# Hybrid decoder layer on eight cores: the input norm's mean squares from a token-major copy of x

### What is the reference?

```python
def rmsnorm(x, g):
    xf = x.astype(jnp.float32)
    y = xf * lax.rsqrt(jnp.mean(xf * xf, axis=-1, keepdims=True) + RMS_EPS)
    return (y * g.astype(jnp.float32)).astype(x.dtype)

def hybrid_layer(x, p_i, attend, g_pre, w_in, ...):
    h = rmsnorm(x, g_pre)                      # this norm is what the change touches
    qa, ka, va, fa, za, qb, kb, vb, zb, ga, gb = jnp.split(h @ w_in, cuts, axis=-1)
    logf = log_sigmoid(fa + b_f)
    o_a, o_b, state = attend(...)              # forgetting attention, dilated attention
    u_a = (o_a * silu(za)) @ w_br_a ; u_b = (o_b * silu(zb)) @ w_br_b
    x = x + rmsnorm((sigmoid(ga) * u_a + sigmoid(gb) * u_b) @ w_out, g_post)
    return x + sigmoid(x @ w_ple_gate) * rmsnorm(p_i @ w_ple, g_ple), state
```

### What does the change do?

The sum over channels no longer goes through GpSimd and TensorE. A second copy of x, with tokens on partitions, is loaded in four blocks of 128 tokens and a block of two, and ScalarE squares each with a row sum. The load stands on SyncE's queue after weight tile 1 and before tile 2. `g_pre` and the forget weights become one transfer, `const` is issued after the fourth chunk instead of first, and ScalarE and VectorE take the first chunk before the forget weights. ScalarE's order is now: all chunks, tile 1, the five squares, tile 2, and then the loop over `SCHED`, which begins with emptying the banks of "f". VectorE takes the roots and tile 2 ahead of its loop.

```diff
-SCHED = ["f", "KA0", "ms", "rs", "VA0", ...
+SCHED = ["f", "KA0", "rs", "VA0", ...
@@ sync: loads
-            for n in range(1, TILES):
+            load(1)
+            for k in range(KB):
+                sp.dma_start(x_tok[k][:, :], A["x_tok"][k * P:(k + 1) * P, :]).then_inc(s_xt[k], 16)
+            sp.dma_start(x_last[:, :], A["x_tok"][SEQ:NT, :]).then_inc(S["xt"], 16)
+            for n in range(2, TILES):
                 load(n)
@@ gpsimd
-            for c in range(1, DC):
-                pool.wait_ge(S["sq"], c + 1)
-                if c > 1:
-                    pool.wait_ge(S["acc"], c - 1)
-                G.tensor_tensor(sq_sum[:, :], sq_sum[:, :], sq[c % 2][:, :], ALU.add).then_inc(S["acc"], 1)
+            pool.wait_ge(s_x[DC - 1], 16)
             pool.dma_start(mask[:, :], A["mask"]).then_inc(S["core"], 16)
             pool.dma_start(tables[:, :], A["tables"]).then_inc(S["table"], 16)
             pool.wait_ge(S["hl"], DC)
-            pool.wait_ge(S["ms"], 1)
+            pool.wait_ge(S["sq"], KB + 1)
@@ tensor
-            def mean_squares():
-                pe.wait_ge(S["const"], 16)
-                pe.wait_ge(S["acc"], DC - 1)
-                b = open_turn("ms")
-                for i, c0 in enumerate((0, P, 2 * P, 3 * P, NT - P)):
-                    ins = mm(b[:, i:i + 1], sq_sum[:, c0:c0 + P], ones[:, 0:1], start=True, stop=True)
-                ins.then_inc(S["use"], 1)
@@ scalar
-            act.dma_start(g_pre[:, :], A["g_pre"]).then_inc(S["g"], 16)
-            act.dma_start(wf_raw[:, :, :], A["wf"]).then_inc(S["wf"], 16)
-            act.dma_start(const[:, :], A["const"]).then_inc(S["const"], 16)
+            act.dma_start(first[:, :], A["first"]).then_inc(S["g"], 16)
...
-            act.wait_ge(S["wf"], 16)
-            af(wf_hi[:, :, :], wf_raw[:, :, :], ACT.Copy).then_inc(S["wfh"], 1)
             for c in range(DC):
                 act.wait_ge(s_x[c], 16)
                 af(h_hi[:, c, :], xT[:, c, :], ACT.Copy, scale=g_pre[:, c:c + 1]).then_inc(S["hh"], 1)
                 if c == 0:
+                    af(wf_hi[:, :, :], wf_raw, ACT.Copy).then_inc(S["wfh"], 1)
                     hi_part(0)
-                if c > 2:
-                    act.wait_ge(S["acc"], c - 2)
-                af(sq[c % 2][:, :] if c else sq_sum[:, :], xT[:, c, :], ACT.Square).then_inc(S["sq"], 1)
-            for n in range(1, AHEAD):
-                hi_part(n)
+                if c == 3:
+                    act.dma_start(const[:, :], A["const"]).then_inc(S["const"], 16)
+            hi_part(1)
+            for k in range(KB):
+                act.wait_ge(s_xt[k], 16)
+                af(x_tok[k][:, :], x_tok[k][:, :], ACT.Square, accum_out=ms[:, k:k + 1]).then_inc(S["sq"], 1)
+            act.wait_ge(S["warm"], 2)
+            act.wait_ge(S["xt"], 16)
+            af(x_last[:, :], x_last[:, :], ACT.Square, accum_out=ms[0:NT - SEQ, KB:KB + 1]).then_inc(S["sq"], 1)
+            hi_part(2)
@@ vector
+            V.memset(ms[:, KB:KB + 1], float(D)).then_inc(S["warm"], 1)
...
+            lo_part(1)
             dve.wait_ge(S["pt"], 16)
             dve.wait_ge(S["const"], 16)
...
-            for n in range(1, AHEAD):
-                lo_part(n)
             def roots():
-                b = turned(dve, "ms")
-                used(V.tensor_scalar(ms[:, :], b[:, 0:KB + 1], 1.0 / D, EPS, ALU.mult, ALU.add), "ms")
...
+                dve.wait_ge(S["sq"], KB + 1)
+                link(V.tensor_scalar(ms[:, :], ms[:, :], 1.0 / D, EPS, ALU.mult, ALU.add))
                 inverse_root(ms[:, :], rs[:, :], rt[:, :], S["root"])
...
+            roots()
+            lo_part(2)
             for s in SCHED:
```

More of the change, by code:

```diff
@@ L74 @@
 GRP = 512
-SCHED = ["f", "KA0", "ms", "rs", "VA0", "QA", "KA1", "vtA0", "tQA", "VA1", "sA0", "QB", "vtA1", "pA0", "KA2", "oA0", "sA1", "VA2", "QZ",
+SCHED = ["f", "KA0", "rs", "VA0", "QA", "KA1", "vtA0", "tQA", "VA1", "sA0", "QB", "vtA1", "pA0", "KA2", "oA0", "sA1", "VA2", "QZ",
          "pA1", "vtA2", "KA3", "oA1", "sA2", "VA3", "zA", "pA2", "vtA3", "tQB", "KB0", "oA2", "sA3", "tz", "VB0", "gen", "G0", "pA3", "qbc",
@@ L212, in build @@
         sel = lambda p, n: const[0:n, C_SEL + p * P:C_SEL + (p + 1) * P]
-        g_pre = sb("g_pre", [P, DC])
+        first = sb("first", [P, DC + DC * AH])
+        g_pre, wf_raw = first[:, 0:DC], first[:, DC:].rearrange("p (c h) -> p c h", h=AH)
         rs_bc = sb("rs_bc", [P, NT])
@@ L225, in build @@
         kvO_tok = sb("kvO_tok", [OWN, 2 * BO])
-        vA_tok, vB_tok = sb("vA_tok", [P, AP_, KB, P]), sb("vB_tok", [P, BP, KB, P])
+        vA_tok = sb("vA_tok", [P, AP_, KB, P])
+        x_last = sb("x_last", [NT - SEQ, D])
+        cursor[0] -= 4 * D
+        vB_tok = sb("vB_tok", [P, BP, KB, P])
         vN_tok = sb("vN_tok", [P, BP, P])
@@ L242, in build @@
         bf = sb("bf", [AH, 1])
-        wf_raw, wf_hi, wf_lo = sb("wf_raw", [P, DC, AH]), sb("wf_hi", [P, DC, AH], F32R), sb("wf_lo", [P, DC, AH], F32R)
+        wf_hi, wf_lo = sb("wf_hi", [P, DC, AH], F32R), sb("wf_lo", [P, DC, AH], F32R)
         ms, rs, rt = sb("ms", [P, KB + 1]), sb("rs", [P, KB + 1]), sb("rt", [P, KB + 1])
@@ L257, in build @@
         xT = sb("xT", [P, DC, NT])
-        sq = [sb(f"sq{i}", [P, NT]) for i in range(2)]
-        sq_sum = sb("sq_sum", [P, NT])
+        x_tok = [sb(f"x_tok{i}", [P, D]) for i in range(KB)]
         start_end = cursor[0]
@@ L301, in build @@
         names = ("const small core table xo g idx pt wf gather lf bufs gend toep gpost "
-                 "sq acc ms root rsbc hh hl wfh wfl relb zero idxr genc "
+                 "xt sq root rsbc hh hl wfh wfl relb zero idxr genc "
                  "job tile hi lo_v lo_p use score mx ex pn fx fe fu fl logf negc far "
@@ L307, in build @@
         s_x = [sem(f"s_xin{c}") for c in range(DC)]
+        s_xt = [sem(f"s_xtok{c}") for c in range(KB)]
         s_w = [sem(f"s_w{i}") for i in range(RING)]
@@ L543, in bias_products, with inverse_roots @@
                 ins.then_inc(S["use"], 1)
-            def mean_squares():
+            def inverse_roots():
                 pe.wait_ge(S["const"], 16)
-                pe.wait_ge(S["acc"], DC - 1)
-                b = open_turn("ms")
-                for i, c0 in enumerate((0, P, 2 * P, 3 * P, NT - P)):
-                    ins = mm(b[:, i:i + 1], sq_sum[:, c0:c0 + P], ones[:, 0:1], start=True, stop=True)
-                ins.then_inc(S["use"], 1)
-            def inverse_roots():
                 pe.wait_ge(S["root"], 1)
@@ L560, in inverse_roots @@
                 spread(b1[:, P:2 * P], rs[:, 3:4])
-                mm(b1[:, 2 * P:2 * P + 2], rs[:, 4:5].to_broadcast([P, P]), ident[:, P - 2:P], start=True, stop=True).then_inc(S["score"], 1)
+                mm(b1[:, 2 * P:2 * P + 2], rs[0:NT - SEQ, KB:KB + 1].to_broadcast([NT - SEQ, P]), ident[0:NT - SEQ, 0:NT - SEQ], start=True, stop=True).then_inc(S["score"], 1)
             def first_projections():
@@ L728, in _ @@
                     pass
-                elif s == "ms":
-                    mean_squares()
                 elif s == "gen":
@@ L1032, in _ @@
             V.memset(st_a[:, :], 0.0).then_inc(S["warm"], 1)
+            V.memset(ms[:, KB:KB + 1], float(D)).then_inc(S["warm"], 1)
             dve.wait_ge(S["g"], 16)
-            dve.wait_ge(S["wfh"], 1)
-            V.tensor_tensor(wf_lo[:, :, :], wf_raw[:, :, :], wf_hi[:, :, :].bitcast(F32), ALU.subtract).then_inc(S["wfl"], 1)
             for c in range(DC):
@@ L1039, in _ @@
                 if c == 0:
+                    dve.wait_ge(S["wfh"], 1)
+                    V.tensor_tensor(wf_lo[:, :, :], wf_raw, wf_hi[:, :, :].bitcast(F32), ALU.subtract).then_inc(S["wfl"], 1)
                     lo_part(0)
+            lo_part(1)
             dve.wait_ge(S["pt"], 16)
@@ L1046, in _ @@
             V.tensor_copy(idx[:, :], idx_f[:, :]).then_inc(S["idxr"], 1)
-            for n in range(1, AHEAD):
-                lo_part(n)
             def roots():
-                b = turned(dve, "ms")
-                used(V.tensor_scalar(ms[:, :], b[:, 0:KB + 1], 1.0 / D, EPS, ALU.mult, ALU.add), "ms")
-                moved(dve, "ms")
-                link(V.memset(st_a[:, 0:1], 0.0))
-                V.memset(st_a[:, 1:2], 0.0).then_inc(S["ms"], 1)
+                dve.wait_ge(S["sq"], KB + 1)
+                link(V.tensor_scalar(ms[:, :], ms[:, :], 1.0 / D, EPS, ALU.mult, ALU.add))
                 inverse_root(ms[:, :], rs[:, :], rt[:, :], S["root"])
@@ L1254, in _ @@
                         low_own("tm1")
-                if s == "ms":
-                    roots()
-                elif s == "rs":
+                if s == "rs":
                     roots_out()
@@ L1386 @@
         "w": weight_tiles(w_in, x["w_br_a"][0], x["w_br_b"][0], x["w_out"][0], x["w_ple"][0], x["w_ple_gate"][0]),
-        "wf": np.ascontiguousarray(w_in[:, COL_F:COL_F + AH].reshape(DC, P, AH).transpose(1, 0, 2)),
-        "g_pre": np.ascontiguousarray(x["g_pre"][0].reshape(DC, P).T),
```

(3 more changed lines are left out.)

### What does the profiler show before the change?

One profiled execution on the slowest core, in us unless ns is written; L12 is line 12 of the kernel. 1 busy time (PEld: TensorE's weight loads), 2 busy tenths in 40 slices (PEclk: granted clock), 3 DMA queues, 4 the chain that ended last, 5 costly groups with the idle time before them and its releaser, 6 DMA issues.

```text
span 288.5 us, 3671 instructions; the slowest of 8 cores (272.8 to 288.5 us)
## 1 busy us (share of the span) xinstructions
PE 245.5 (85%) x1382; PEld 182.0 (63%) x1382; DVE 164.2 (57%) x279; ACT 127.5 (44%) x189; POOL 86.6 (30%) x73
## 2 busy tenths in 40 slices
PE   0699799599999997999999299999699990995693
PEld 0478779348788776885997299756654550553451
DVE  0599778966236155213552744499604862869871
ACT  3675097035145246037523414348151814566350
POOL 3494815012034012031846900003300301108521
PEclk9999999859999998999999968888658885688587
DMA  6995698257538727602999266455601399698690
GB/s 175 261 321 183 164 279 220 87 153 264 130 109 227 212 80 243 152 2 80 268 282 249 100 164 207 142 161 206 193 25 48 42 250 311 154 346 277 175 90 21
DMA packets 17033, 50.86 MB, mean 176 GB/s; under 512 B 4622, under 2 KB 4622, under 8 KB 16871
## 3 DMA queue, kind: packets, MB, share of 16 engines
q1 hardware_dynamic: 14487, 42.91, 51.7%
q0 software_dynamic: 2096, 7.19, 9.4%
q10 hardware_dynamic: 432, 0.53, 0.6%
HBM read 49.64 MB, written 3.32 MB: 184 GB/s over the span
## 4 chain that ended last, share of the span: by engine, by line
PE 50%; DVE 19%; DMA 16%; POOL 5%; issue 5%; ACT 3%; SPq 0%; DVEq 0%; ACTq 0%; POOLq 0%
PE pj L518 37%; DMA w_raw<-in_w 7%; DVE w_lo L1012 7%; DMA kv_past<-in_cache_a_kv,idx 4%; DMA xT<-in_xT 4%; DVE h_lo L1038 3%; PE tr L826 2%; PE sc L679 2%; POOL kv_past L485 2%; PE tr L718 2%; PE sc L678 2%; DVE x_own L1338 1%; POOL kv_buf L491 1%; POOL kv_past L454 1%; ACT w_hi L846 1%
## 5 line engine op out<-in xcount | busy, mean ns | idle before, releaser
L846 ACT ACTIVATE w_hi<-w_raw 128x1024 fp32r<-128x1024 f32 x76 | 78.7, 1052 | 57.9 <-PE pj L518 31.2
L1012 DVE TENSOR_TENSOR w_lo<-w_raw,w_hi 128x1024 fp32r<-128x1024 f32 x60 | 77.5, 1310 | 41.6 <-ACT w_hi L846 38.3
L427 POOL TENSOR_TENSOR w_lo<-w_raw,w_hi 128x1024 fp32r<-128x1024 f32 x16 | 40.0, 2507 | 143.2 <-ACT w_hi L846 143.2
L518 PE MATMUL pj<-h_hi,w_hi 128*128 128x258 f32 (+1 forms) x224 | 67.1, 300 | 6.1 <-POOL w_lo L427 5.9
L518 PE MATMUL pj<-h_hi,w_lo 128*128 128x258 f32 (+1 forms) x224 | 65.7, 293 | 0.0
L518 PE MATMUL pj<-h_lo,w_hi 128*128 128x258 f32 (+1 forms) x224 | 65.6, 293 | 0.0
L518 PEld LDWEIGHTS pj<-h_hi,w_hi 128*128 128x128 f32 x224 | 45.1, 202 | 8.3 <-POOL w_lo L427 6.0
L518 PEld LDWEIGHTS pj<-h_lo,w_hi 128*128 128x128 f32 x224 | 45.2, 202 | 0.0
L518 PEld LDWEIGHTS pj<-h_hi,w_lo 128*128 128x128 f32 x224 | 45.1, 202 | 0.0
L518 PE MATMUL pj<-w_hi,h_hi 128*66 128x512 f32 x72 | 30.9, 429 | 0.0
L518 PE MATMUL pj<-w_lo,h_hi 128*66 128x512 f32 x72 | 30.3, 420 | 0.0
(11 more groups left out here) (285 smaller groups left out, 340.2 us busy)
## 6 DMA issues: line engine op xcount, KB each, us to landing
w_raw<-in_w SPq DMA_DIRECT2D x76, 512.0 KB, 5.2
xT<-in_xT SPq DMA_DIRECT2D x8, 257.0 KB, 10.2
out_buf<-in_buf POOLq DMA_DIRECT2D x6, 256.0 KB, 5.2
out_buf<-in_buf POOLq DMA_DIRECT2D x3, 254.0 KB, 4.5
toep<-gen_dram POOLq DMA_DIRECT2D x4, 176.0 KB, 11.5
kv_buf<-in_buf POOLq DMA_DIRECT2D x2, 256.0 KB, 4.0
const<-in_const ACTq DMA_DIRECT2D x1, 480.5 KB, 7.9
x_own<-in_xo POOLq DMA_DIRECT2D x1, 264.0 KB, 6.0
```

Source lines behind the costliest of these rows:

```text
L427: G.tensor_tensor(w_lo[n % HIRING][:, :], w_raw[n % RING][:, :], w_hi[n % HIRING][:, :].bitcast(F32), ALU.subtract).then_inc(S["lo_p"], 1)
L518: ins = mm(out, lhs[a], rhs[b], start=first and i == 0, stop=last and i == 2)
L846: af(w_hi[n % HIRING][:, :], w_raw[n % RING][:, :], ACT.Copy).then_inc(S["hi"], 1)
L1012: V.tensor_tensor(w_lo[n % HIRING][:, :], w_raw[n % RING][:, :], w_hi[n % HIRING][:, :].bitcast(F32), ALU.subtract).then_inc(S["lo_v"], 1)
```

### How fast was the old version?

| what | value |
|---|---|
| time, median of 3 runs (range) | 283.76 us (282.88 to 284.56) |
| profiled execution, slowest core: span | 288.5 us (cores 272.8 to 288.5 us) |
| PE / DVE / ACT / POOL busy, share of the span | 85% / 57% / 44% / 30% |
| matmul of 128x258, mean | 0.30 us |
| chain that ended last, first entries | PE 50%, DVE 19%, DMA 16% |
| x chunks (`xT`) | 8 x 257 KB |
| weight tiles (`w_raw`) | 76 x 512 KB |
| `const` | 480.5 KB |

### Did it help?

Slower: a run takes 2.0% more time than it did.

| | before | after |
|---|---|---|
| time, median (range), 4 runs each | 284.16 us (282.88 to 285.14) | 289.11 us (288.75 to 291.40) |
| ratio to before, 95% interval | | 1.0201 (1.0142 to 1.0259) |
| core 6 of the profiled run: span | 281.3 us | 286.9 us |
| core 6: first root spread / VA0b resumes | 31.07 / 32.34 us | 35.95 / 37.31 us |
| first root spread, median of the 8 cores | 30.8 us | 36.2 us |

A forecast was written before the change was run, and what follows sets the result against it. TensorE's restart with VA0b bounds the kernel: x_tok lands at 23.9 us, ScalarE's chain lets VA0a start at 27.3, plus 3.6 and 1.3 us gives 32.2, 0.6 us later than before; forecast 284.4 us, range 281.0 to 286.6 us.

The forecast's parts named there:

- everything follows the moment at which TensorE resumes with VA0b: Opening: TensorE resumes VA0b at 31.58 us after the inverse roots; the change is worth what it moves that restart.
- the serial chain on ScalarE: Last block's square, two-token square, tile 2, about 1.0 us each, then bank of "f", 0.4 us; VA0a near 27.3 us.
- the landing of x_tok at 23.9 us: Opening transfers: x_tok lands near 23.9 us, after 6.2 MB in all, the last slice having run at 321 GB/s.
- VA0b was forecast for 32.2 us: TensorE's restart behind VA0a and the 1.3 us spread: 32.2 us, 0.6 us later than in the kernel before.
- VA0a at 3.6 us: TensorE, before the spread: VA0a's 24 matmuls take 3.6 us, by 14.34 us for 96.
- the clock only as a rival: TensorE, idle about 5 us, restarts at 0.42 us per matmul: VA0a 1.8 us longer, 286.2 us; slower by over 0.5%: 0.32.
- The freed GpSimd and TensorE work: Opening: removing running sum, squares between chunks and five sums, with "f" and "KA0" ending earlier, frees some 3 us alone.

### Why was the prediction wrong?

**The main cause.** The token-major copy of x (x_tok) is 2.1 MB that must land before the roots, and it lands too late: the fourth of its blocks is there at 27.7 us, the inverse roots are begun at 29.95 us, and TensorE starts VA0a, the first half of the projection behind "f" and "KA0", at 31.27 us (all on the core that ended last). Before, the roots were begun at 28.56 us on that core, and VA0a ran beside them and ended 1.6 us ahead of their spread. With 1.57 MB of that load left out, and ScalarE's order unchanged, the kernel took 0.998 times the time before (interval 0.992 to 1.005; 1.006 by the medians of all runs) against 1.020 for the whole change.

**What was right.** The prediction held that everything follows the moment at which TensorE resumes with VA0b, the second half, behind the spread of the roots. The first spread of the roots moved by 5.4 us (median of eight cores, 30.8 to 36.2 us), the time by 5.0 us, and the 96 matmuls behind it took 14.38 us as against 14.34 us. That holds as long as VA0b runs at the same clock: with the banks of "f" emptied early and the weight tiles behind x_tok held back the spread came only 0.3 us later than before, but the matmuls behind it were done 2.9 us later, as VA0b ran at the lower clock. The prediction named the serial chain on ScalarE: last squares, tile 2, then the bank that TensorE waits for. That wait is the new one in the trace, 7.9 us. From landing to the start of VA0a it had 3.4 us (27.3 less 23.9); the trace has 3.6 us (31.27 less 27.7).

**The step that failed: the landing of x_tok at 23.9 us.** The prediction let the block land when all bytes up to its own, 6.2 MB, had moved at 321 GB/s. It landed at 27.7 us, 3.8 us later, and that is most of the miss: VA0b was forecast for 32.2 us and resumed at 37.3 us, which is 3.8 us from the landing, 0.2 us from the chain on ScalarE and 1.2 us from VA0a, less 0.1 us at the spread. The rate was as forecast, 6.1 MB moved by 23.9 us; but the block's last byte was not the last of the first 6.2 MB to move. By 27.7 us 7.4 MB had moved (7 us each at 159, 247 and 319 GB/s, and 6.7 us at 339 GB/s), so tiles 2 to 4, issued behind it, had taken a share. That share is the smaller part. With the banks of "f" emptied early and these tiles held back until the block had landed, it was there at 26.3 us, again on core 6: 6.1 MB had moved by 24 us, and the last 0.2 MB took 2.3 us, with the DMA engines busy a share of 0.53 and then 0.14. On the mean of eight cores its square began at 26.4 us, against 26.9 to 28.1 us in three kernels without the hold. So it is not enough to count bytes at the full rate: the last transfers come in thinner. Why they do was not isolated; const, mask and tables, 0.95 MB beside x_tok, were not taken away alone. In "DMA: Bandwidth & Descriptors", section "Issuing engines are not separate DMA queues", the Trainium skill says that transfers from every issuing engine run on the same 16 DMA engines and interleave. The trace fits it: from 14 to 21 us SyncE's queue moved 1.70 MB and ScalarE's, which carries const, 0.48 MB.

**The second step: VA0a at 3.6 us, with the clock only as a rival.** The prediction took VA0a as a quarter of the 14.34 us of 96 matmuls. But 24 of those 96 have 512 columns; VA0a's own 24 of 258 columns take 2.91 us at a granted clock of 1.00 and took 4.84 us here, 1.2 us over the term. The slow restart stood only as the strongest way to a loss, at 1.8 us. It was no side case. TensorE did no work from 23.3 to 31.3 us, and its granted clock was 0.52 in the stage from 28 to 35 us. With filler matmuls in the gap the clock stayed at 1.00, VA0a took the 2.91 us, and the spans of cores that kept a granted clock of 0.9 or more fell by 1.9 us on the mean. That the price of 1.8 us lies so near is partly luck: 0.42 us per matmul against 0.30 us adds 1.4 us to 3.6 us, and 3.6 and 1.8 us would have made 5.4 us. "TensorE: Matmul & The Clock Gate" of the Trainium skill, section "Part 1: The HAM clock gate", has an idle array fall back to 1.2 GHz. The trace agrees, with 0.42 us per matmul of 258 columns after the gap and 0.28 us later.

**How the parts add.** By the spans of the same kind of cores, leaving out 1.57 MB of the load gave 4.6 us, and emptying the bank early 2.1 us, against a loss of 5.3 us; each is uncertain by about 1 us. The two do not add up. Both together gave 6.9 us by 12 spans only, but in the traces the matmuls behind the spread were done at 47.4 us with both and at 46.4 us with the shorter load alone (51.8 us after, 46.1 us before, medians of eight cores): with the bank free early TensorE waits for the roots instead, and VA0b starts at a granted clock of 0.50. The landing is the larger part, and the order on ScalarE only costs because the landing is late. The merged first transfer and the later const, with the old sums, gave 0.998 (0.993 to 1.003): nothing that can be measured. The freed GpSimd and TensorE work, which the prediction took for some 3 us, bought little. On the same core the first projections ended at 23.3 us instead of 25.2 us and then waited. And the sums were not what the roots had waited for: on core 6 of the kernel before TensorE had them at 26.2 us, while VectorE split three weight tiles until 28.56 us and only then began the roots.

### What carries over to other kernels?

A second copy of an input in another layout is paid in transfers at the place where it stands in the queue: if the startup is full of transfers, ask which wait will end at its last byte, and take for that byte a landing that a trace shows, not bytes over the peak rate; here the total was right to 0.1 MB and the last block still came 3.8 us late. Before an in-order engine is given work that waits for data, look at what stands behind it in its program: here a copy of 0.37 us held TensorE for 7.9 us. When a change opens a gap of several microseconds in front of TensorE, put the slow restart into the sum, and price it with matmuls of the same shape: here a gap of 7.9 us made 24 matmuls 1.9 us longer. Closing one such gap can open the next, as it did when the bank was emptied early.

### What was not expected of the hardware?

- Landing does not follow bytes in the queue: with no weight tile issued behind it, the fourth of four blocks still came only 0.5 to 1.7 us earlier, while the stage's rate fell to 178 GB/s from 338 GB/s in the stage before it and the DMA engines' busy share to 0.14 in its last microsecond.
- In the kernel with the banks emptied early, pairs of cores fell to a granted clock of about 0.81 from 40 us on and kept it for over 150 us; the mean clock of 18 of 48 core runs was below 0.86, and of 20 of 32 with one block loaded as well. The kernel before, beside them, had none in 104 (2 in 104 in its second group), and the kernel with the banks early and the tiles held back none in 32. What sets it off was not found. The mean spans leave such cores out.
